# The feed-forward of a two-layer trunk, split into an up phase and a down phase

**Profile.** The page is one execution under the profiler, slowest core; times in us unless marked ns, Lnnn a source line. Parts: engine busy times, 40 slices in busy tenths (PEclk is TensorE's granted clock), DMA queues, the critical chain, the costliest instruction groups (busy, mean ns, idle before and its releaser), DMA issues. The chain is left out here.

```text
span 3252.6 us, 39418 instructions
## 1 busy us (share of the span) xinstructions
PE 2980.1 (92%) x13974; PEld 2390.3 (73%) x13974; DVE 1379.3 (42%) x1827; ACT 1113.7 (34%) x1882; POOL 979.9 (30%) x538
## 2 busy tenths in 40 slices
PE   7998498989889799999999599999996999999997
PEld 5886365656558688888888378788874888888885
DVE  2002777777765433333333711333227333333335
ACT  3233666666664322212221422311114222221222
POOL 1222534343424232233222232122323323223323
PEclk9999698989899899999999799899997999999998
DMA  3101200000003211111110321412204111111102
GB/s 116 45 29 27 47 6 10 6 12 4 13 16 143 105 47 44 39 64 40 50 39 13 129 78 58 156 52 77 77 26 176 39 64 52 39 39 64 45 20 110
DMA packets 82624, 180.09 MB, mean 55 GB/s; under 512 B 37250, under 2 KB 53954, under 8 KB 71618
## 3 DMA queue, kind: packets, MB, share of 16 engines
q1 hardware_dynamic: 82500, 178.59, 15.6%
HBM read 149.28 MB, written 29.29 MB: 55 GB/s over the span
## 5 line engine op out<-in xcount | busy, mean ns | idle before, releaser
L509 DVE TENSOR_TENSOR y<-y,banks 128x1024 f32<-128x1024 f32 x176 | 214.5, 1219 | 187.3 <-PE banks L566 183.3
L462 POOL TENSOR_TENSOR ffn_p_loa<-ffn_prod,ffn_p_hia 128x1024 fp32r<-128x1024 f32 x22 | 53.6, 2436 | 673.4 <-ACT ffn_p_hia L430 673.4
L1635 DVE TENSOR_TENSOR att_pT_lo<-banks,att_pT_hi 128x512 fp32r<-128x512 f32 (+1 forms) x296 | 202.7, 688 | 70.0 <-ACT att_pT_hi L1543 52.9
L297 PE MATMUL banks<-hT_hi,ffn_up_hia 128*128 128x512 f32 x704 | 218.2, 391 | 11.2 <-DVE ffn_up_loa L512 11.2
L495 DVE SCALAR_TENSOR_TENSOR ffn_conv_g<-banks,ffn_cur,ffn_conv_g 128x1023 f32<-128x1023 f32 x44 | 56.4, 1282 | 381.0 <-ACT ffn_conv_g L420 381.0
L297 PE MATMUL banks<-hT_hi,ffn_up_loa 128*128 128x512 f32 x704 | 217.6, 390 | 0.0
L297 PE MATMUL banks<-hT_lo,ffn_up_hia 128*128 128x512 f32 x704 | 217.6, 390 | 0.0
L1543 ACT ACTIVATE att_pT_hi<-banks 128x512 fp32r<-128x512 f32 (+1 forms) x296 | 176.6, 597 | 119.6 <-PE banks L1718 118.1
L297 PE MATMUL banks<-hT_hi,ffn_up_lob 128*128 128x512 f32 x704 | 216.8, 389 | 0.0
L297 PE MATMUL banks<-hT_hi,ffn_up_hib 128*128 128x512 f32 x704 | 216.7, 389 | 0.0
L297 PE MATMUL banks<-hT_lo,ffn_up_hib 128*128 128x512 f32 x704 | 216.7, 389 | 0.0
(11 more groups left out here) (274 smaller groups left out, 7191.3 us busy)
## 6 DMA issues: line engine op xcount, KB each, us to landing
ffn_raw_upa<-in_ffn_w_up SPq DMA_DIRECT2D x22, 1024.0 KB, 4.8
ffn_raw_upb<-in_ffn_w_up SPq DMA_DIRECT2D x22, 1024.0 KB, 4.8
ffn_raw_down<-in_ffn_w_down SPq DMA_DIRECT2D x22, 1024.0 KB, 4.7
x_mid<-norm_x SPq DMA_DIRECT2D x24, 512.0 KB, 2.6
norm_x<-x_mid SPq DMA_DIRECT2D x12, 1024.0 KB, 10.1
norm_x<-in_x SPq DMA_DIRECT2D x8, 1024.0 KB, 9.8
v_raw<-in_sg_w_v SPq DMA_DIRECT2D x16, 512.0 KB, 3.4
v_normed<-v SPq DMA_DIRECT2D x8, 1024.0 KB, 3.8
```

The source lines that it names most:

```text
L297: last = nc.tensor.matmul(chip.banks[:, first_bank + half, :], w[:, k, :], h[:, k, half * HALF:(half + 1) * HALF], start=(k == 0 and j == ...
L462: nc.gpsimd.tensor_tensor(p_lo[c][:], prod[:], p_hi[c][:].bitcast(F32), ALU.subtract).then_inc(prod_split, 1)
L509: nc.vector.tensor_tensor(y[:, t, :], y[:, t, :], pair(banks[:, b:b + 2, :]), ALU.add).then_inc(y_free, 1)
L1635: nc.vector.tensor_tensor(pT_lo[n % 2][0:rows, :], banks[0:rows, 4 + n % 2, :], pT_hi[n % 3][0:rows, :].bitcast(F32), ALU.subtract).then_i ...
```

**Old kernel.**

| what | before |
|---|---|
| median of 3 runs | 3256.73 us (3256.65 to 3258.81) |
| profiled execution, span | 3252.6 us |
| TensorE matmul busy | 2980.1 us, 92% |
| VectorE / ScalarE / GpSimd busy | 1379.3 / 1113.7 / 979.9 us |
| first feed-forward, 1110 to 1780: TensorE busy, granted clock | 670.00 of 670 us, 1.00 |
| its end, 1795 to 1830: the same | 23.50 of 35 us, 0.85 |
| its end, 1830 to 1870: the same | 12.36 of 40 us, 0.67 |
| second feed-forward, 2520 to 3182: the same | 662.00 of 662 us, 1.00 |
| its end, 3213 to 3237: the same | 22.58 of 24 us, 0.88 |
| its end, 3237 to 3253: the same | 0.00 of 16 us, 0.57 |

**Reference program.**

```python
def rmsnorm(x, g):
    y = x * lax.rsqrt(jnp.mean(x * x, axis=-1, keepdims=True) + EPS)
    return y * g

def conv_ffn(x, w_up, conv_w, conv_b, w_down):
    h = x @ w_up                       # (T, D) @ (D, 2F)
    h = causal_depthwise_conv(h, conv_w, width=3) + conv_b
    g, val = jnp.split(h, 2, axis=-1)
    return (jax.nn.silu(g) * val) @ w_down

for i in range(2):
    g = norm_gains[i]
    h = rmsnorm(x, g[0])
    m = nsa_mixer(h, ...) if i == 0 else sg_mixer(h, ...)
    x = x + rmsnorm(m, g[1])
    h = rmsnorm(x, g[2])
    x = x + rmsnorm(conv_ffn(h, w_up[i], conv_w[i], conv_b[i], w_down[i]), g[3])
```

**Modification.** The feed-forward becomes two phases. The first makes all 22 up products, with all eight banks in use (two sets of four), and stores each block's gated rows (512 KB) in a DRAM scratch. The second makes the down product for token tiles 0 to 3, summed over all 22 blocks in the eight banks, and then for tiles 4 to 7. For each of the 44 steps it loads a block of w_down (512 KB) and half of a block's gated rows (256 KB) into two raw buffers, and splits them into one of five slots. The first and the last three blocks of a half are done tile by tile, the others block by block. The norms of tiles 0 to 3 are placed among the steps of the second half, reading y straight from the banks; those of tiles 4 to 7 and the transposes follow at its end. The hardware loops are unrolled. The buffers' addresses and the host layout of w_down change with it; the Norm class stays for the other stages, and the new class repeats its operations.

```diff
+class Down:
+    SLOTS, EDGE, TILES = 5, 3, 4
+    SLOT_AT, RAW_W_AT, RAW_P_AT, X_AT, GAIN_AT, STATS_AT = (136, 148, 180, 192, 164), 124, 132, 100, 116, 205
...
+    def turn_bank(self, n):
+        b = 2 * (n - 2 if n in (4, 5) else n % 2)
+        return self.chip.banks[:, b:b + 2, :]
+    def load(self, sp, j):
+        f, half, b = j % self.parts, j // self.parts, j % 2
+        if j >= 2:
+            sp.wait_ge(self.w_lo_done, j - 1)
+        sp.dma_start(self.raw_w[b][:], self.w[f * P:(f + 1) * P, :]).then_inc(self.w_loaded[b], 16)
+        if j >= 2:
+            sp.wait_ge(self.p_lo_done, j - 1)
+        sp.wait_ge(self.p_stored[f % 2], 16 * (f // 2 + 1))
+        sp.dma_start(self.raw_p[b][:], self.p_in[f][:, half * HALF:(half + 1) * HALF]).then_inc(self.p_loaded[b], 16)
...
+    def sync(self, sp, loaded):
+        gains = [(self.g_post, self.post_gain)] + ([(self.g_pre, self.pre_gain)] if self.pre_gain is not None else [])
+        for j in range(loaded, self.parts):
+            self.load(sp, j)
+            if j == loaded + 2:
+                for buffer, source in gains:
+                    sp.dma_start(buffer[:], source.broadcast_to([P, D])).then_inc(self.gains_loaded, 16)
+                for t in range(4):
+                    self.load_x(sp, t)
+        for j in range(self.parts, 2 * self.parts):
+            self.load(sp, j)
+            if j == self.parts + 8:
+                for t in range(4):
+                    self.store_x(sp, t)
+            if j == self.parts + 10:
+                if self.pre_gain is not None:
+                    sp.wait_ge(self.x_normed, 4)
+                sp.wait_ge(self.x_stored, 64)
+                for t in range(4, NT):
+                    self.load_x(sp, t)
+        if self.coming:
+            sp.wait_ge(self.used, 2 * self.parts)
+            for buffer, source in self.coming:
+                sp.dma_start(buffer, source).then_inc(self.came, 16)
+        for t in range(4, NT):
+            self.store_x(sp, t)
+        sp.wait_ge(self.x_stored, 16 * NT)
+        if self.coming:
+            sp.wait_ge(self.came, 16 * len(self.coming))
+    def stream_hi(self, act, j):
+        s = j % self.SLOTS
+        if j >= self.SLOTS:
+            act.wait_ge(self.used, j - self.SLOTS + 1)
+        act.wait_ge(self.w_loaded[j % 2], 16 * (j // 2 + 1))
+        self.nc.scalar.activation(self.w_hi[s][:], self.raw_w[j % 2][:], ACT.Copy).then_inc(self.w_hi_done, 1)
+        act.wait_ge(self.p_loaded[j % 2], 16 * (j // 2 + 1))
+        self.nc.scalar.activation(self.p_hi[s][:], self.raw_p[j % 2][:], ACT.Copy).then_inc(self.p_hi_done, 1)
...
+    def root_y(self, act, t):
+        if t % 4 == 3:
+            act.wait_ge(self.used, (t // 4 + 1) * self.parts)
+        else:
+            act.wait_ge(self.y_done, t + 1 - t // 4)
+        self.root_mean_square(act, 0, self.y_bank(t), self.y_squared, self.y_root, t)
...
+    def scalar(self, act, ahead):
+        K = self.parts
+        for j in range(ahead, K + 2):
+            self.stream_hi(act, j)
+        self.root_y(act, 0)
+        self.root_y(act, 1)
+        self.stream_hi(act, K + 2)
+        self.root_y(act, 2)
+        self.stream_hi(act, K + 3)
+        self.root_y(act, 3)
+        for t in range(4):
+            self.stream_hi(act, K + 4 + t)
+            self.root_x(act, t)
+        for j in range(K + 8, 2 * K):
+            self.stream_hi(act, j)
...
+    def stream_w_lo(self, pool, j):
+        s = j % self.SLOTS
+        pool.wait_ge(self.w_hi_done, j + 1)
+        self.nc.gpsimd.tensor_tensor(self.w_lo[s][:], self.raw_w[j % 2][:], self.w_hi[s][:].bitcast(F32),
+                                     ALU.subtract).then_inc(self.w_lo_done, 1)
...
+    def stream_p_lo(self, dve, j):
+        s = j % self.SLOTS
+        dve.wait_ge(self.p_hi_done, j + 1)
+        self.nc.vector.tensor_tensor(self.p_lo[s][:], self.raw_p[j % 2][:], self.p_hi[s][:].bitcast(F32),
+                                     ALU.subtract).then_inc(self.p_lo_done, 1)
...
+    def product(self, pe, half, f, t):
+        nc, K, j = self.nc, self.parts, half * self.parts + f
+        s, b = j % self.SLOTS, 2 * t
+        if t == 0:
+            pe.wait_ge(self.p_lo_done, j + 1)
+            pe.wait_ge(self.w_lo_done, j + 1)
+        if f == 0 and half:
+            pe.wait_ge(self.y_normed, t + 1)
+        for x, (p, w) in enumerate(((self.p_hi, self.w_hi), (self.p_hi, self.w_lo), (self.p_lo, self.w_hi))):
+            for d in range(2):
+                last = nc.tensor.matmul(self.chip.banks[:, b + d, :], p[s][:, t * P:(t + 1) * P], w[s][:, d * HALF:(d + 1) * HALF],
+                                        start=(f == 0 and x == 0), stop=(f == K - 1 and x == 2))
+        if t == self.TILES - 1:
+            last.then_inc(self.used, 1)
+        elif f == K - 1:
+            last.then_inc(self.y_done, 1)
+    def finish(self, pe, half, t):
+        for f in range(self.parts - self.EDGE, self.parts):
+            self.product(pe, half, f, t)
+    def turn(self, pe, n):
+        if self.pre_gain is None:
+            return
+        pe.wait_ge(self.x_normed, n + 1)
+        if n in (2, 3, 6, 7):
+            pe.wait_ge(self.lo_done, {2: 1, 3: 2, 6: 3, 7: 4}[n])
+        else:
+            pe.wait_ge(self.y_normed, {0: 5, 1: 6, 4: 7, 5: 8}[n])
+        bank = self.turn_bank(n)
+        for k in range(KD):
+            last = self.nc.tensor.transpose(bank[:, k // 4, (k % 4) * P:(k % 4 + 1) * P],
+                                            self.chip.y[:, n, k * P:(k + 1) * P], self.chip.ident[:])
+        last.then_inc(self.turned, 1)
+    def begin(self, pe, half, bank_free=None):
+        for t in range(self.TILES):
+            if bank_free is not None:
+                bank_free(t)
+            for f in range(self.EDGE):
+                self.product(pe, half, f, t)
+        for f in range(self.EDGE, self.parts - self.EDGE):
+            for t in range(self.TILES):
+                self.product(pe, half, f, t)
+    def tensor(self, pe, bank_free):
+        self.begin(pe, 0, bank_free)
+        for t in range(self.TILES):
+            self.finish(pe, 0, t)
+        self.begin(pe, 1)
+        self.finish(pe, 1, 0)
+        self.finish(pe, 1, 1)
+        self.turn(pe, 0)
+        self.finish(pe, 1, 2)
+        self.turn(pe, 1)
+        self.finish(pe, 1, 3)
+        for n in range(2, NT):
+            self.turn(pe, n)
+def ffn_stage(nc, chip, ctx, tag, w_up, w_down, conv, p_store, down):
...
+    up_hi = [chip.at(f"ffn_up_hi{c}", Y_AT + 16 * j, [P, 2, KD, P], F32R) for j, c in enumerate("ab")]
+    up_lo = [chip.at(f"ffn_up_lo{c}", Y_AT + 8 + 16 * j, [P, 2, KD, P], F32R) for j, c in enumerate("ab")]
+    cg = [chip.at(f"ffn_conv_{c}", 100 + 4 * j, [P, T]) for j, c in enumerate("gv")]
+    prod = [chip.at(f"ffn_prod{b}", 108 + 4 * b, [P, T]) for b in range(2)]
...
+    up_bank = lambda n, s: banks[:, 4 * (n % 2) + 2 * s:4 * (n % 2) + 2 * s + 2, :]
+    AHEAD = 3
+    down = Down(nc, chip, tag, KF, p_store, p_stored, w_down, **down)
     block = ctx.enter_context(nc.Block())
...
+        def store(n):
+            sp.wait_ge(prod_ready, n + 1)
+            sp.dma_start(p_store[n], prod[n % 2][:]).then_inc(p_stored[n % 2], 16)
...
+        for n in range(KF - 1):
+            if n + 2 < KF:
+                if n:
+                    sp.wait_ge(up_w_ready, n)
+                sp.dma_start(raw_up[n % 2][:], w_up[n + 2].rearrange("p (s k c) -> p s k c", s=2, k=KD)).then_inc(up_loaded[n % 2], 16)
+            else:
+                for j in range(2):
+                    down.load(sp, j)
+            store(n)
+        down.load(sp, 2)
+        store(KF - 1)
+        for b in range(2):
+            sp.wait_ge(p_stored[b], 16 * (KF // 2))
+        down.sync(sp, AHEAD)
...
+        for n in range(KF):
+            if n == KF - 1:
+                for j in range(AHEAD):
+                    down.stream_hi(act, j)
+            centred(n)
+            if n + 2 < KF:
+                split_up(n + 2)
+            gated(n)
+        act.wait_ge(up_w_ready, KF - 1)
+        down.scalar(act, AHEAD)
...
-        def add_down(i, t):
-            dve.wait_ge(down_done, i * NT + (t + 1))
-            b = 4 + 2 * (t % 2)
-            nc.vector.tensor_tensor(y[:, t, :], y[:, t, :], pair(banks[:, b:b + 2, :]), ALU.add).then_inc(y_free, 1)
+            nc.vector.tensor_tensor(prod[n % 2][:], prod[n % 2][:], cg[1][:], ALU.mult).then_inc(prod_ready, 1)
...
+        for n in range(KF):
+            if n == KF - 1:
+                for j in range(AHEAD):
+                    down.stream_p_lo(dve, j)
+            convolve(n)
+            gate_value(n)
+        down.vector(dve, AHEAD)
...
-        def up(c, n, first=False):
-            if not first:
-                pe.wait_ge(up_w_ready, n + 1)
+        for n in range(KF):
+            if n:
+                pe.wait_ge(up_w_ready, n)
             for s in range(2):
-                if first:
+                if n == 0:
```

(192 more changed lines are left out.)

139 lines of the change are left out of this document (25 added, 114 removed).

**Predicted.** TensorE was taken to bound both feed-forward stages, with each stage's end on the path. Savings of 13 to 14 us (last) and 36 (first) sum to 50, less 3 for waits: 3210 us, range 3200 to 3226.

**After the run.** New time over old: 0.9839, so faster.

The kernel after takes 3204.9 us (median of 4 runs, 3204.04 to 3207.05) against 3256.7 before: ratio 0.9839, interval 0.9825 to 0.9853, so 51.8 us or 1.6% faster. Forecast: 3210, range 3200 to 3226. The two profiled executions differ by 49.1 us (3252.6 and 3203.5).

A forecast was written before the change was run, and what follows sets the result against it.

The forecast's parts named there:

- The middle of a stage stays as long as it is: Both feed-forward stages: matmul count and shapes unchanged, so no time change before the end; dropping 88 adds to y buys nothing.
- The last stage saves 13 to 14 us: End of the last feed-forward: 48.5 us after the final up product becomes 35, with 21.8 of matmuls.
- The first feed-forward saves 36 us: End of the first feed-forward: 75.0 us up to the next stage's first work becomes 39, with 21.8 of matmuls.
- Three us off for small waits at the two seams: Deduction of 3 us from the summed saving of 50, for small waits at the seams, giving 3210 us.
- The sum of 50 us: Saving forecast for the ends of both feed-forward stages together, before 3 us were taken off.
- The streams keep up, 3.5 us a step against 5.4: Down-phase loads and splits: two buffers with a 7 us turn need 3.5 us a step, below 5.4 of matmuls.
- Four tiles normed under the second half, and the time of the chain filled: Stage ends: early blocks' down products fill the up-product, convolution, gate and split chain; four tiles are normed under the second half.

**Why the prediction was right.**

The main cause: each feed-forward's end was set by a queue of eight norms on VectorE that could only start behind the last up product. The change moves half of this queue under products that run anyway, and it fills TensorE's gap, the seam, in front of it. With all eight norms put back behind the last products, and the two phases and the filled seam left, the kernel took 3250.4 us: 45.5 of the 51.5 us that it had gained were lost.

**The middle of a stage stays as long as it is.** It held. All matmuls keep their pace of 0.227 us, and the 88 adds per feed-forward that go were worth nothing there: TensorE had not waited on them before the stage's end. At the end it did, 6.9 us in the first feed-forward and 0.9 in the second, and that was part of the gain.

**The last stage saves 13 to 14 us.** Measured 15.4. The terms shifted against each other. Counted from the stage's first matmul, the products end 23.5 us behind the point at which the last up product ended before, and not 21.8. Of these 1.7 us, 0.4 is a wait for a stream, and 1.2 is the stage's start: its first 14 matmuls took 5.9 us in the trace after and 4.6 in the one before. The tail from the last matmul is 9.6 us and not 13: the store was taken as 7 us, and takes 4.2 from the end of the last sum with x (3199.3) to the end of the span, as it did before the change (3.7).

**The first feed-forward saves 36 us.** Measured 34.7. The products end 25.6 us behind that point and not 21.8, among it 1.5 us of wait for a stream and two groups of transposes that stand in front of the last tiles' products. The turns and norms behind them took 14.7 us with the stage change and not 17.

**Three us off for small waits at the two seams.** The waits on the streams were 1.9 us in both stages together. The sum of 50 us without this deduction is what the two stages lost (50.0); the timed runs have 51.8, and the forecast of 3210 is 5 us too high. That the sum comes out so well is in part luck: the time to the last product was 1.7 and 3.8 us longer than forecast, the tails 3.4 and 2.3 us shorter, and that cancels.

**The streams keep up, 3.5 us a step against 5.4.** Right in the outcome: 912 matmuls in a row without a wait. Its terms were not all right. VectorE's low part of the product rows, which the sum did not price, took 2.38 us in the mean, and one load took 9.56 us where 3.4 was taken. Five slots of split data and a step of 5.4 us covered both.

**Four tiles normed under the second half, and the time of the chain filled.** Both were named and both are at work, but the prediction did not part them. The runs do in part. Taking four tiles' norms out of the kernel before, its seam left, gave 18.6 us. With the seam filled and all eight norms behind the products, TensorE was done 28.5 us earlier in the two stages, and the kernel gained 6.0 us: the queue of norms, 3.6 or 6.1 us a tile, set the end, and in the second feed-forward it started no earlier than before (714.2 us into the stage in both kernels), as that kernel held the first norm back to the sixth tile. What the filled seam gives to a queue that may start with it stays open; so does how the 51.5 us divide between the two. With four tiles gone from the queue, TensorE's time at the seam counts in full: a wait of 5.3 us put back there in each stage cost 12.0 us, more than the waits themselves.

Finishing tiles 4.1 us apart, longer than one tile's norm, is part of it too: with one block and not three done tile by tile at the edges of each half, the tiles finish 1.4 us apart, and the kernel took 3223.1 us, 18 us more. By the traces 5.8 us of this is TensorE's wait for free banks between the halves.

**What to carry to other kernels.**

At a stage's end compare the rate at which tiles come out of TensorE with the rate at which the engines behind can norm them; if the second is slower, the gain is in having fewer tiles to treat there, so finish half of the output early and treat it under the products of the other half. Filling TensorE's gap helps such a queue only as far as it lets the queue start earlier, so look at when the first tile is treated and not only at when the last product ends: products done 28.5 us earlier gave 6.0 us where the first norm was held back. Once the queue is short, TensorE's gap counts in full. Let the last tiles finish further apart than one tile's treatment takes.

**What the runs showed of the hardware.**

**VectorE waits for GpSimd when both of its inputs are in SBUF.** The low part of the product rows, 128x512 with both inputs in SBUF, and the same shape with one input in the banks, from the costliest groups of the page after (busy, mean ns of one):

```profile
L529 DVE TENSOR_TENSOR down_p_lo<-down_raw_p,down_p_hi 128x512 fp32r<-128x512 f32 x88 | 208.9, 2383 | 202.7 <-ACT down_p_hi L438 202.7
...
L1871 DVE TENSOR_TENSOR att_pT_lo<-banks,att_pT_hi 128x512 fp32r<-128x512 f32 (+1 forms) x296 | 203.1, 688 | 70.3 <-ACT att_pT_hi L1779 52.0
```

2383 against 688 ns; the shortest of the 88 took 677. The timelines of VectorE and of GpSimd show why. VectorE's operation becomes ready while GpSimd's runs, and is not over before it (2994.17 against 2993.62).

```profile
2991.70 2.47 DVE L529 TENSOR_TENSOR down_p_lo<-down_raw_p,down_p_hi 128x512 fp32r<-128x512 f32 x1 [2.11 <-ACT down_p_hi L438]
```

```profile
2991.22 2.40 POOL L503 TENSOR_TENSOR down_w_lo<-down_raw_w,down_w_hi 128x1024 fp32r<-128x1024 f32 x1 [2.18 <-ACT down_w_hi L436]
```

The norm's scaling shows it by source (duration in ns, min/median/max), in the kernel after:

```profile
L536 DVE SCALAR_TENSOR_TENSOR y<-banks,down_stats,down_g_post x16: 1283/1284/1286, 1687.9 to 3195.6; 128x1024 f32<-128x1024 f32 x16
L536 DVE SCALAR_TENSOR_TENSOR y<-down_x,down_stats,down_g_pre x8: 1285/2382/3234, 1706.7 to 1826.6; 128x1024 f32<-128x1024 f32 x8
```

The Trainium skill, "SBUF — State Buffer", section "SBUF: two separate sides", says that VectorE and GpSimd have a pair of ports in common as an exclusive lock: of a GpSimd operation and a VectorE operation with two SBUF inputs (the latter only against a GpSimd operation that reads SBUF) the one that starts first holds it for its whole length, and the other blocks fully. The traces agree: 2.38 us in the mean and 2.47 in the row above beside GpSimd's 2.40, and 1.28 without exception where one input comes from the banks.

This is also in the pace of the queue of norms: in the kernel before GpSimd's sums with x (2.3 to 2.4 us each) start some 3.6 us apart at the end of the second feed-forward, and VectorE's scaling of the next tile, both inputs in SBUF, takes 2.3 to 2.4 us beside them and took 1.28 in the first tile, when GpSimd was idle.

**A short wait of TensorE costs more than its length.** After 5.3 us of idling the first eight matmuls took 3.56 us and not 1.8, at a granted clock of 0.73 in the window, a mix of 1.2 and 2.4 GHz; the third to sixth of them stand 0.43 us apart, and 0.227 is the pace before the wait. The price varies: behind the same wait in the first feed-forward 14 matmuls took 5.9 us and not 3.2, and in the kernel before, behind 6.05 us, 14 took 6.1. So the waits cost 1.7 to 2.9 us beyond their length. The Trainium skill, "TensorE: Matmul & The Clock Gate", section "Wait — 56ns, not 53.3ns?", gives 426.7 ns from start to start at 512 columns and 1.2 GHz, which agrees, and 215.7 ns at 2.4 GHz, where the traces here have 227; the measured figure is the one used in this text.
